# Bias table product first, band and bias rows by GpSimd's queue, x converted without breaks, and ScalarE's tables loaded by hand, in a hybrid attention layer on eight cores

### What is the reference?

```
h = rms_norm(x, ln_mix_g[l])
proj = h @ w_in[l]
qa, ka, va, cq, ckv, kpe, qc, kc, vc, ga, gb, gc = jnp.split(proj, offsets, axis=-1)
ya = diff_attention(qa, ka, va, positions, table_a, lam_q1, lam_k1, lam_q2, lam_k2, ...)
yb = mla_attention(cq, ckv, kpe, positions, ...)
yc = swa_sink_attention(qc, kc, vc, positions, table_c, sinks, ...)
merged = sigmoid(ga) * (ya @ p_a) + sigmoid(gb) * (yb @ p_b) + sigmoid(gc) * (yc @ p_c)
x = x + merged @ w_o[l]
x = x + conv_ffn(rms_norm(x, ln_ffn_g[l]), w_up, conv_w, conv_b, w_down)

def rel_bias(table, q_pos, k_pos):
    rel = q_pos[..., :, None] - k_pos[..., None, :]
    return jnp.take(table, t5_bucket(rel), axis=0)
```

### What does the change do?

1. `reach` and `pos` are asked for by SP ahead of `h_own`. PE's first instruction is the product of the bias table; DVE copies `tvec_sb` right behind its first memset; ACT's queue stores `tvec` right behind `small`.
2. `wide` and the eight `h_bias_c` rows are issued by GpSimd's queue, on one semaphore (`c_band_in`), on which `mirrored` now waits for all nine.
3. `const` is asked for by SP behind unit 0. `masks_c`, `pos_near` and the twelve `pat_h` DMAs are asked for by SP behind the last quarter of x.
4. ACT converts x in one loop: the high parts of pair p+1 stand ahead of the squares of pair p, with no DMA between them.
5. The scalars of lambda (about 14 small DVE instructions and ACT's Exp) move: the Exp behind the root of qa, DVE's part between gates 9 and 10.
6. ACT's tables are loaded by hand: `natural_log_exp_and_others` at the start, `silu_and_others` ahead of the sines, `sigmoid_and_others` ahead of the gates, the first again behind them, `silu_and_others` behind the feed-forward root.
7. `root` becomes Ln and Exp on ACT, without DVE's reciprocal.

```diff
         @block.sync
         def _(sp):
+            sp.dma_start(reach, t["reach"]).then_inc(s("pos_in"), 16)
+            sp.dma_start(pos[:], t["pos"]).then_inc(s("pos_in"), 16)
...
                 sp.dma_start(raw_of(u)[:, 0:n], t["units"][u][:, 0:n]).then_inc(raw_loaded[RAW_SLOT[u]], 16)
+                if u == 0:
+                    sp.dma_start(const[:], t["const"]).then_inc(s("const_in"), 16)
                 if u in X_AFTER:
...
+                if u == max(X_AFTER):
+                    sp.dma_start(masks_c[:], t["masks_c"]).then_inc(s("c_late_in"), 16)
+                    sp.dma_start(pos_near, ...).then_inc(s("c_late_in"), 16)
+                    sp.wait_ge(s("pat_clear"), 1)
+                    for h in range(4):
+                        for at, col, m, rows in ((0, "pat_a", 8, 4), (8, "m0", 2, 4), (10, "pat_b", 8, 2)):
+                            sp.dma_start(pat_h[32 * h:32 * h + rows, at:at + m], ...).then_inc(s("c_late_in"), 16)
@@ gpsimd
+            pool.wait_ge(s("tvec_stored"), 16)
+            pool.dma_start(wide[:], bass.AP(tvec.tensor, A_HEADS * 384, [[1, P], [384, C_HEADS], [1, 256]]))\
+                .then_inc(s("c_band_in"), 16)
+            for h in range(C_HEADS):
+                pool.dma_start(h_bias_c[2 * h:2 * h + 2, :], ...).then_inc(s("c_band_in"), 16)
             pool.wait_ge(s("bias_ready"), 1)
@@ tensor
+            pe.wait_ge(s("small_in"), 16)
+            pe.wait_ge(s("pos_in"), 32)
+            mm(ps[0][0:N_BIAS, S:S + 384], sm("table", 0, N_BUCKETS), reach, True, True).then_inc(s("start_sums"), 1)
             whole("qc", 0, h_own, ("own_h", {0: 1, KC // 2: 2}))
             whole("qc", 1, h_own)
-            pe.wait_ge(s("small_in"), 16)
-            pe.wait_ge(s("const_in"), 32)
-            mm(ps[0][0:N_BIAS, S:S + 384], sm("table", 0, N_BUCKETS), reach, True, True).then_inc(s("start_sums"), 1)
+            pe.wait_ge(s("const_in"), 16)
...
-                pe.wait_ge(s("c_band_in"), 16)
+                pe.wait_ge(s("c_band_in"), 16 * (1 + C_HEADS))
@@ scalar
-                A.activation(y, a, ACT.Sqrt).then_inc(s("rs_out"), 1)
+                A.activation(y, a, ACT.Ln).then_inc(s("rs_out"), 1)
+                act.wait_ge(s("rs_out"), 2 * state["asked"] - 1)
+                A.activation(y, y, ACT.Exp, scale=-0.5).then_inc(s("rs_out"), 1)
...
-            act.wait_ge(s("own_in1"), 16)
-            act.dma_start(const[:], t["const"]).then_inc(s("const_in"), 16)
-            act.dma_start(pos[:], t["pos"]).then_inc(s("pos_in"), 16)
-            act.dma_start(reach, t["reach"]).then_inc(s("const_in"), 16)
-            act.dma_start(masks_c[:], t["masks_c"]).then_inc(s("c_late_in"), 16)
-            act.dma_start(pos_near, ...).then_inc(s("c_late_in"), 16)
+            A.preload_act_table_set("natural_log_exp_and_others")
+            act.wait_ge(s("tvec_copied"), 1)
+            act.dma_start(tvec, tvec_sb).then_inc(s("tvec_stored"), 16)
...
-            high(0)
-            high(1)
-            act.wait_ge(s("tvec_copied"), 1)
-            act.dma_start(tvec, tvec_sb).then_inc(s("tvec_stored"), 16)
-            act.wait_ge(s("lam_sums"), 1)
-            A.activation(lam[:, 2:4], lam[:, 0:2], ACT.Exp).then_inc(s("lam_exp"), 1)
-            squares(0)
-            act.wait_ge(s("tvec_stored"), 16)
-            act.dma_start(wide[:], ...)      (and 8 of h_bias_c, 12 of pat_h)
-            for pair in range(1, 4):
+            for pair in range(4):
                 high(2 * pair)
                 high(2 * pair + 1)
-                squares(pair)
+                if pair:
+                    squares(pair - 1)
+            squares(3)
...
             norm_root(NORM_QA, 4, rs=rs_qa)
+            act.wait_ge(s("lam_sums"), 1)
+            A.activation(lam[:, 2:4], lam[:, 0:2], ACT.Exp).then_inc(s("lam_exp"), 1)
...
             queries_b(0)
+            A.preload_act_table_set("silu_and_others")
             act.wait_ge(s("angles"), 1)
...
             key_square(0)
+            A.preload_act_table_set("sigmoid_and_others")
             gated(0, sig_c[:])
             for branch in (1, 2):
                 gated(branch, sig[:, branch - 1])
+            A.preload_act_table_set("natural_log_exp_and_others")
...
             root(ff_rs[:, 0, :], ff_rs[:, 2, :])
+            A.preload_act_table_set("silu_and_others")
@@ vector
-                dve.wait_ge(s("rs_out"), state["roots"])
-                step(V.reciprocal(y, y))
+                dve.wait_ge(s("rs_out"), 2 * state["roots"])
                 newton(a, y, h)
...
-            V.memset(pat_h[:], 0.0)
+            V.memset(pat_h[:], 0.0).then_inc(s("pat_clear"), 1)
+            dve.wait_ge(s("start_sums"), 1)
+            V.tensor_copy(tvec_sb, ps[0][0:N_BIAS, S:S + 384]).then_inc(s("tvec_copied"), 1)
...
-            dve.wait_ge(s("c_late_in"), 16 * (C_HEADS + 2 + 12))
+            dve.wait_ge(s("c_band_in"), 16 * (1 + C_HEADS))
+            dve.wait_ge(s("c_late_in"), 16 * (2 + 12))
             biases(0)
...
-            for n in range(6, GATES_2):
+            for n in range(6, 10):
+                gate(n)
+            (the scalars of lambda and far_h, moved here from behind square_pair(1))
+            for n in range(10, GATES_2):
                 gate(n)
```

More of the change, by code:

```diff
@@ L405, in _ @@
                     sp.dma_start(xs[:, 2 * q:2 * q + 2, :], t["xT"][:, 2 * q:2 * q + 2, :]).then_inc(s(f"x_in{q}"), 16)
+                if u == max(X_AFTER):
+                    sp.dma_start(masks_c[:], t["masks_c"]).then_inc(s("c_late_in"), 16)
+                    sp.dma_start(pos_near, bass.AP(t["pos_row"].tensor, S - 3 * P, [[0, P], [1, 3 * P]]))\
+                      .then_inc(s("c_late_in"), 16)
+                    sp.wait_ge(s("pat_clear"), 1)
+                    for h in range(4):
+                        for at, col, m, rows in ((0, "pat_a", 8, 4), (8, "m0", 2, 4), (10, "pat_b", 8, 2)):
+                            sp.dma_start(pat_h[32 * h:32 * h + rows, at:at + m],
+                                         t["const"][rows * h:rows * (h + 1), CONST[col][0]:CONST[col][0] + m])\
+                              .then_inc(s("c_late_in"), 16)
             for i in range(2):
@@ L1020, in squares @@
                     A.activation(xs[:, k, :], xs[:, k, :], ACT.Square).then_inc(s("x_sq"), 1)
-            high(0)
-            high(1)
-            act.wait_ge(s("tvec_copied"), 1)
-            act.dma_start(tvec, tvec_sb).then_inc(s("tvec_stored"), 16)
-            act.wait_ge(s("lam_sums"), 1)
-            A.activation(lam[:, 2:4], lam[:, 0:2], ACT.Exp).then_inc(s("lam_exp"), 1)
-            squares(0)
-            act.wait_ge(s("tvec_stored"), 16)
-            act.dma_start(wide[:], bass.AP(tvec.tensor, A_HEADS * 384, [[1, P], [384, C_HEADS], [1, 256]]))\
-               .then_inc(s("c_band_in"), 16)
-            for h in range(C_HEADS):
-                act.dma_start(h_bias_c[2 * h:2 * h + 2, :],
-                              bass.AP(tvec.tensor, (A_HEADS + C_AT[h]) * 384, [[1, 2], [1, 256]])).then_inc(s("c_late_in"), 16)
-            for h in range(4):
-                for at, col, n, rows in ((0, "pat_a", 8, 4), (8, "m0", 2, 4), (10, "pat_b", 8, 2)):
-                    act.dma_start(pat_h[32 * h:32 * h + rows, at:at + n],
-                                  t["const"][rows * h:rows * (h + 1), CONST[col][0]:CONST[col][0] + n]).then_inc(s("c_late_in"), 16)
-            for pair in range(1, 4):
+            for pair in range(4):
                 high(2 * pair)
                 high(2 * pair + 1)
-                squares(pair)
+                if pair:
+                    squares(pair - 1)
+            squares(3)
             for i in range(2):
@@ L1540, in biases @@
                                 mask_c.unsqueeze(1).broadcast_to([P, 4, 256]), ALU.add).then_inc(s("band_read"), 1)
+            dve.wait_ge(s("const_in"), 16)
             dve.wait_ge(s("x_ss"), 1)
@@ L1659, in _ @@
             normalise_c(1)
-            for n in range(6, GATES_2):
+            for n in range(6, 10):
+                gate(n)
+            neg_lam, inv_size, neg_share, bound, epsilon = (lam[:, j:j + 1] for j in (5, 9, 8, 10, 11))
+            dve.wait_ge(s("lam_exp"), 1)
+            step(V.tensor_tensor(lam[:, 4:5], lam[:, 3:4], lam[:, 2:3], ALU.subtract))
+            step(V.tensor_scalar(lam[:, 5:6], lam[:, 4:5], -A_LAMBDA_INIT, None, ALU.add))
+            step(V.tensor_scalar(lam[:, 8:9].bitcast(I32), neg_lam.bitcast(I32), EXPONENT, None, ALU.bitwise_and))
+            step(V.tensor_scalar(lam[:, 8:9], lam[:, 8:9], 1.0, None, ALU.max))
+            step(V.reciprocal(inv_size, lam[:, 8:9]))
+            step(V.tensor_tensor(neg_share, neg_lam, inv_size, ALU.mult))
+            for limit, value in ((bound, OVERFLOWS), (epsilon, EPS)):
+                step(V.tensor_scalar(limit, inv_size, value, None, ALU.mult))
+                step(V.tensor_tensor(limit, limit, inv_size, ALU.mult))
+            for h in range(A_HEADS):
```

(4 more changed lines are left out.)

24 lines of the change are left out of this document (3 added, 21 removed).

### Where does the old version spend its time?

How to read it: one execution, slowest core, us unless ns; L and a number is a source line. 1 busy time by engine, 2 the same in 40 slices (tenths; PEclk the granted TensorE clock), 3 DMA queues, 4 the chain that set the end, 5 groups by cost and what they waited for, 6 DMA issues and landing times.

```text
span 633.8 us, 8995 instructions; the slowest of 8 cores (622.7 to 633.8 us)
## 1 busy us (share of the span) xinstructions
PE 524.5 (83%) x3618; PEld 469.6 (74%) x3618; DVE 297.4 (47%) x739; ACT 190.8 (30%) x337; POOL 29.7 (5%) x28
## 2 busy tenths in 40 slices
PE   1336977999799799999897567957987899999995
PEld 1223866899699789999656536744777899999994
DVE  0428476411294456531284764354331445445554
ACT  0327225310431312211254111512410244443452
POOL 0000000000200302301200000000000000000000
PEclk9778979798799899999968869898796988888998
DMA  7951235377322402341100104000029999999200
GB/s 223 289 165 34 100 100 168 100 203 256 127 96 93 150 1 67 72 99 35 36 1 0 34 0 134 0 1 0 2 45 340 336 338 330 334 336 351 83 2 33
DMA packets 25957, 81.01 MB, mean 128 GB/s; under 512 B 2684, under 2 KB 7224, under 8 KB 25400
## 3 DMA queue, kind: packets, MB, share of 16 engines
q1 hardware_dynamic: 21216, 74.86, 36.1%
q10 hardware_dynamic: 4696, 5.54, 3.8%
HBM read 79.85 MB, written 0.54 MB: 127 GB/s over the span
## 4 chain that ended last, share of the span: by engine, by line
PE 70%; DVE 15%; DMA 6%; ACT 4%; issue 3%; ACTq 1%; SPq 0%; DVEq 0%
PE ps L514 66%; PE ps L523 4%; DMA pos<-in_pos 2%; DMA h_own<-in_xT 1%; DMA raw<-in_units 1%; DVE ps L1814 1%; DMA tvec<-sig 1%; DVE hT L1447 1%; ACTq L1037 1%; DVE kb L1929 1%; DVE xs L1453 1%; DVE ps L1848 1%; DVE w_lo L381 1%; ACTq L1033 1%; ACT L995 0%
## 5 line engine op out<-in xcount | busy, mean ns | idle before, releaser
L514 PE MATMUL ps<-w_hi,hT 128*128 128x256 f32 (+1 forms) x688 | 124.7, 283 | 2.9 <-DVE qb L1678 1.6
L514 PEld LDWEIGHTS ps<-w_hi,hT 128*128 128x128 f32 x688 | 107.6, 192 | 3.4 <-DVE qb L1678 1.8
L514 PE MATMUL ps<-w_lo,hT 128*128 128x256 f32 (+1 forms) x344 | 97.1, 282 | 0.0
L514 PEld LDWEIGHTS ps<-h_own,raw 128*128 128x128 f32 x544 | 72.2, 215 | 23.2 <-DMA raw<-in_units 15.6
L514 PE MATMUL ps<-h_own,raw 128*128 128x130 f32 x544 | 73.9, 301 | 18.3 <-DMA raw<-in_units 15.4
L514 PEld LDWEIGHTS ps<-w_lo,hT 128*128 128x128 f32 x344 | 65.9, 192 | 0.0
L514 PEld LDWEIGHTS ps<-hf,raw_y 128*128 128x128 f32 x384 | 49.7, 210 | 3.3 <-issue 2.6
L514 PE MATMUL ps<-hf,raw_y 128*128 128x130 f32 x384 | 50.0, 295 | 2.4 <-DVE hf L1950 2.4
L514 PE MATMUL ps<-w_hi,aT 128*128 128x512 f32 x88 | 35.6, 451 | 3.2 <-DVE aT L1963 3.2
L381 POOL TENSOR_TENSOR w_lo<-raw,w_hi 128x1024 fp32r<-128x1024 f32 (+1 forms) x10 | 21.9, 2204 | 268.2 <-ACT w_hi L975 268.1
L514 PEld LDWEIGHTS ps<-hf,raw_x 128*128 128x128 f32 x224 | 30.5, 216 | 0.6
(11 more groups left out here) (330 smaller groups left out, 823.1 us busy)
## 6 DMA issues: line engine op xcount, KB each, us to landing
raw<-in_units SPq DMA_DIRECT2D x66, 512.0 KB, 4.5
raw_y<-in_units SPq DMA_DIRECT2D x39, 512.0 KB, 16.8
raw_x<-in_units SPq DMA_DIRECT2D x25, 512.0 KB, 18.9
xs<-in_xT SPq DMA_DIRECT2D x4, 1024.0 KB, 20.2
wide<-tvec ACTq DMA_DIRECT2D x1, 1024.0 KB, 7.8
h_bias<-in_h_mask ACTq DMA_DIRECT2D x2, 512.0 KB
raw<-in_units SPq DMA_DIRECT2D x2, 384.0 KB, 4.0
raw<-in_units SPq DMA_DIRECT2D x2, 320.0 KB, 3.7
```

What stands on the lines that cost most here:

```text
L514: return pe.matmul(o, a, b, start=start, stop=stop, skip_group_check=True)
```

### How fast was the old version?

| | |
|---|---|
| median of 3 runs (lowest to highest) | 633.62 us (633.26 to 636.89) |
| the profiled execution | 635.59 us |
| its span (the slowest core, 5) | 633.8 us |
| spans of cores 0 to 7 | 623.9, 632.6, 626.3, 629.7, 622.7, 633.8, 624.2, 625.9 us |
| granted TensorE clock of cores 0 to 7 | 0.878, 0.877, 0.878, 0.876, 0.883, 0.880, 0.892, 0.885 |
| busy on core 5: PE, PEld, DVE, ACT, POOL | 524.5, 469.6, 297.4, 190.8, 29.7 us |

### What happened to the run time?

Run time went down by 3.3%.

The changed kernel takes 612.39 us (median of 6 runs, 611.69 to 632.26), the kernel before 633.44 us (6 runs, 628.11 to 638.16) beside it: a ratio of 0.967 (95% interval 0.963 to 0.971), so 3.3% faster, about 21 us. The forecast was 617.3 us in a range of 611.0 to 625.0. The direction held, and so did the mechanism in the main; the size was 16.3 us where 21.0 came.

The account below looks back on a forecast made before the run. The start was taken to bound it: PE, nearly full afterwards, is starved in the first 66 us while ACT issues DMAs. Terms 12.0 + 3.3 + 1.0 = 16.3 us off the median 633.62 gave 617.3 us, range 611 to 625.

Parts of the forecast that it names:

- Term A: Conversion of x before the token product: the new order gains 12.0 us, bounds 9.2 to 14.6.
- The layout: Conversion steps in the new order with old durations: DVE's weight parts end at 50.6 instead of 63.4, gain 12.8 us.
- the charge for `wide`: In the conversion, `wide` landing among the quarters of x delays the third by 3.2 us; 0.8 us was deducted.
- a sign against it: In the conversion: ACT waiting on the third or fourth quarter of x would show the forecast wrong.
- Moved queues: Band DMAs on GpSimd's queue and fourteen more SP issues cost nothing; some 47 us are there for the nine.
- Term B: Between token product and gate 1: three table loads of 1.28 us leave the chain, 3.3 us gained, bounds 1.9 to 3.8.
- an upper bound of 3.8: Between token product and gate 1: the gain in us if all three table loads count in full.
- Term C: Feed-forward root: without table load and reciprocal the Newton steps start about 1.0 us earlier, bounds 0.5 to 1.3.
- Deeper: Before the output product: core 5's 4.81 us wait ahead of `wo` goes too, priced at 614 us; chance 0.2.
- Less: Conversion: `wide` takes 7.8 us from both late quarters of x, gain there only 4.7, time 624.6 us; chance 0.15.
- Slower: From about 78 us on: GpSimd's queue lands the band 23 us late for `mirrored`, 640 us; chance 0.03.
- No change: Whole kernel: PE gives all back through a lower clock or later waits, 630 us; chance 0.05.

Follow-up runs that it names:

- the two kernels that part the tables from the rest: Kernel before with only hand-loaded tables and Ln/Exp roots, 646.22 us; changed kernel with automatic tables, Sqrt and reciprocal, 640.11 us; both beside 651.73 of before.
- the control: The changed kernel run again unaltered, on another chip: 617.88 us beside 635.26 of the kernel before.

### Why was the prediction right, and where its size was off?

**Term A, the conversion: right, in its sum with some luck.** The layout gave the low parts of pair 0 at 25.0, the pair sums ending at 29.9, 37.7, 43.4 and 48.2, and the weight parts at 50.6. Core 0 has 24.82, 29.64, 37.94, 43.36, 48.09 and 50.36. The 12.8 us without the charge for `wide` are what the slowest core gained at the token product. Two parts of the working hold less well than the sum. The third quarter landed at 32.5, not 30.3, and ACT waited 4.15 us for it, which the prediction had named as a sign against it; it cost about 1 us at the sum of pair 1 (36.71 where the copy was done at 35.7) and was made up, by luck, by query chunk 2 running at the high clock (2.08 us instead of 2.55). And `wide` delayed the late quarters by 5 us, not 3.2; of the charge of 0.8 only 0.3 arrived at the token product when it was held back, as the sum that started 1.1 us sooner then ran at the low clock.

The layout was made on core 5, the slowest, and its gain is not that of every core. The mean gain is 10.9. Before, the queue instructions cost the cores unequally; core 4, beside core 5's:

```profile
30.28 2.95 ACTq L1033 DMA_DIRECT2D h_bias_c<-tvec  x8
33.25 3.79 ACTq L1037 DMA_DIRECT2D pat_h<-in_const  x12
37.09 2.19 ACT L1014 ACTIVATE hT<-xs,small 128x1024 fp32r<-128x1024 f32 x2 [7.91 <-issue]
```

From the store's issue to the third block it took 12.4 us here and 15.9 on core 5; over all cores 12.4 to 14.5 on the even ones, 15.3 to 16.0 on the odd ones. The stage that was removed had spread the pairs.

**Moved queues: right.** `wide` landed at 31, a little past the 30 that was named, and was there 31 us ahead of its reader; PE did not wait for any of the nine. SP's fourteen more issues, 5.9 us, delayed nothing that the chain of waits shows.

**Term B, the tables: the step that was mis-sized.** 3.3 us were predicted; 5.5 came from before to after, and 5.2 and 5.3 in the two kernels that part the tables from the rest. The loads and what hangs on them are worth 3.9, against an upper bound of 3.8: that "at the second, DVE must also copy the second cq chunk", for which 0.5 was taken off, hid nothing. The other 1.5 to 1.7 is a term that the sum lacked: behind the gaps that the loads leave, PE was granted 0.79 and 0.82; with the gaps filled or gone it has 0.87 to 1.00. The trace of before has these clocks; the prediction read the clock only around the first sums.

**Term C, the feed-forward root: right.** 1.0 predicted, 1.1 between the two table kernels on one chip; of the 1.6 from before to after the other 0.5 was not traced further.

**The rival *Deeper* came true in part.** The wait ahead of `wo` is gone in the profile of the changed kernel, 4.81 to 0.18 us, and the slowest core gained 3.6 between A's scores and `wo`. Its reason held in the main: of the 5.1 us by which core 5 asked for its unit behind core 4, 3.6 stood there at the token product. The cause of that lag was another than the landings named there, the queue instructions. But the wait isn't gone for good: the control shows 4.25 us on core 4. Whether it appears depends on how far two neighbours are apart, and the change took only one source of that away. The leveling in the first stage is contained in the 12.8; the wait came on top. From core 5 to core 0 the table sums up as 12.8 + 6.0 - 1.4 + 3.6 + 2.1 + 0.9 = 24.0, where the forecast had 12.0, 3.3 and 1.0; the mean of the cores gives 10.9 + 5.5 + 1.6 = 18.0 of 20.4. Of the remaining 2.4, 1.3 come behind the start of the feed-forward product, where nothing was changed but one table load; they were not tested. The control's 17.4 is near the forecast's 16.3, with a first term of 10.9 in the mean instead of 12.0 and a second of 5.5 instead of 3.3: there too the sum is closer than its terms.

**The other rivals.** *Less* shows in its mechanism, ACT waiting for x that `wide` delays, at about 1 us instead of 8: the quarters came at 32.5 and 37.0, not at 38.1 and 41.9. *Slower* is refuted: the large DMA of GpSimd's queue landed after 15.8 us, 31 us ahead of its reader. *No change* is refuted.

### What carries over to other kernels?

DMA issues and a wait for a DMA inside the instruction stream of a computing engine hold back what stands behind them in the program, here by their full time; put them behind its critical stretch, on whichever queue. When a load or a wait is removed from an engine that PE waits for, read PE's granted clock behind the gap too and count what it gives back. And ask where neighbouring cores drift apart: where both burst, the stage that spread them can cost the one behind a second time.

### What did the runs show of the hardware that was not expected?

- The same 20 issues of ACT's queue took 6.7 us on core 4 and 8.6 us on core 5 in the profile of before, and the longer time was on the odd core of every pair there.
- The 1 MB load of `wide` by GpSimd took 1.15 us to issue and 15.8 us to land among the loads of x, 6.6 to 10.1 us over the cores when these were done; it took 7.8 from ACT's queue. In flight among them, it delayed two quarters of x by 5 us each. The eight small ones took 4.03 us to issue, as on ACT's queue (3.62).
- Behind a shorter wait PE can be slower: with x earlier and the last sum 1.1 us sooner, the sum ran at 0.53 and took 3.3 us on one core, instead of 1.00 and 1.85 us. In the stretch ahead of it PE was busy about half of the time in both.
- 22 matmuls that nobody reads, placed in gaps, took the clock behind them from 0.72 and 0.77 (core 1 of the one kernel) to 1.00 (core 2 of the other) and the stretch from 54.8 to 53.3 us in the mean.
- Seven cores that asked for a 512 KB unit 2.2 to 5.6 us after their neighbour had begun a burst of such loads waited 1.5 to 4.8 us for it; on all other cores it was 1.3 us at most.
